# Latent attention: values held in the array in 64-column tiles, and transposes between the score chunks

## The diff under test

Five things change, all in the latent attention:

- The operands of the value product swap places: v (128 keys x 64 columns) is stationary, `t_probsT` (128 x 128) is moving. The result is transposed, 64 rows (dims) x 128 queries. Products of even k go to PSUM partitions 0 to 63, of odd k to 64 to 127, so the two halves of the array's columns are used in turn, and each half sums nine products. All 18 stand in one burst at the end of a step.
- ACT copies the 128 x 128 result to `t_oT` (`move_out`), and one matmul more (`add_halves`) with `t_oT` stationary and `t_halves` (two identities on top of each other) moving turns it back and adds the halves. It comes one unit later.
- The column of ones is not multiplied any more: the exponential sums its rows with `accum_out` into `t_sums`, and `normalise` adds those three numbers.
- The transposes of unit u-1 stand between the score chunks of unit u. The pieces of the exponential become 512, 1024 and 768 columns; the maximum takes each of the five chunks by itself.
- ACT moves groups 0 and 2, DVE groups 1, 3 and 4.

The diff, cut to its core (the end of each layer, which runs the same steps once more, is left out):

```diff
+class HalvedAttention(Attention):
...
+    def turn(self, pe, u, g, tiles, piece):
+        pe.wait_ge(self.exp_done, u.n * self.n_exp + (piece + 1))
+        if g >= 2 or not u.first:
+            pe.wait_ge(self.probsT_done[g % 2], u.n * self.per[g % 2] + g // 2)
+        self.core.hold(pe, "pe")
+        for i, (lo, width) in enumerate(tiles[4 * g:4 * g + 4]):
+            tr = self.nc.tensor.transpose(self.ps_t[g % 2][0:width, i, :], self.probs[:, u.p, lo:lo + width], self.ident[:, :])
+        tr.then_inc(self.turn_done, 1)
+    def multiply(self, pe, u, tiles, v_of):
+        if u.h == 0 and not u.first:
+            pe.wait_ge(self.out_done, u.q.n)
+            self.core.hold(pe, "pe")
+        for k, (lo, width) in enumerate(tiles):
+            if k % 4 == 0:
+                g = k // 4
+                pe.wait_ge(self.probsT_done[g % 2], u.n * self.per[g % 2] + (g // 2 + 1))
+                self.core.hold(pe, "pe")
+            half = slice(HD * (k % 2), HD * (k % 2) + HD)
+            mm = self.nc.tensor.matmul(self.ps_oT[half, :], v_of(k), self.probsT[0:width, k, :], start=(k < 2), stop=(k >= len(tiles) - 2))
+        mm.then_inc(self.value_done, 1)
+    def make_halves(self, dve):
+        self.nc.vector.tensor_tensor(self.halves[:, :], self.ident[:, 0:HD], self.ident[:, HD:P], ALU.add).then_inc(self.halves_done, 1)
+    def move_out(self, act, u):
+        act.wait_ge(self.value_done, u.n + 1)
+        if not u.first:
+            act.wait_ge(self.sum_done, u.n)
+        self.core.hold(act, "act")
+        self.nc.scalar.activation(self.oT[:, :], self.ps_oT, ACT.Copy).then_inc(self.oT_done, 1)
+    def add_halves(self, pe, u):
+        pe.wait_ge(self.oT_done, u.n + 1)
+        if u.first:
+            pe.wait_ge(self.halves_done, 1)
+        self.core.hold(pe, "pe")
+        self.nc.tensor.matmul(self.ps_o[:, u.h, :], self.oT[:, :], self.halves[:, :], start=True, stop=True).then_inc(self.sum_done, 1)
+    def normalise(self, dve, q):
+
+        dve.wait_ge(self.sum_done, q.n * UNITS + UNITS)
+        self.core.hold(dve, "dve")
...
-    pieces = [(0, 1024), (1024, 2048), (2048, n_keys)]
-    halves = [(0, 1536), (1536, n_keys)]
+    pieces = [(0, 512), (512, 1536), (1536, n_keys)]
+    piece_of = (0, 1, 1, 2, 2)
+    on_act = (0, 2)
...
                 def exp(u):
                     act.wait_ge(at.max_done, u.n + 1)
                     hold(act, "act")
-                    for lo, hi in pieces:
-                        nc.scalar.activation(at.probs[:, u.p, lo:hi], at.ps_s[:, lo:hi], ACT.Exp,
-                                             bias=at.stat[:, u.p:u.p + 1]).then_inc(at.exp_done, 1)
+                    for i, (lo, hi) in enumerate(pieces):
+                        nc.scalar.activation(at.probs[:, u.p, lo:hi], at.ps_s[:, lo:hi], ACT.Exp, bias=at.stat[:, u.p:u.p + 1],
+                                             accum_out=at.sums[:, u.q.p, u.h, i:i + 1]).then_inc(at.exp_done, 1)
 
                 def move(u):
-                    at.to_sbuf(act, "act", lambda o, i: nc.scalar.activation(o, i, ACT.Copy), u, 0, groups, tiles)
+                    for g in on_act:
+                        at.to_sbuf(act, "act", lambda o, i: nc.scalar.activation(o, i, ACT.Copy), u, g, groups, tiles)
 
                 def body(pair, before):
                     for u, last in units_of(pair, before):
                         if last:
                             move(last)
                         exp(u)
-                move(Unit(over_queries(act, body), UNITS - 1))
+                        if last:
+                            at.move_out(act, last)
+                move(last)
+                at.move_out(act, last)
...
-                def maximum(u):
-                    for i, (lo, hi) in enumerate(halves):
-                        dve.wait_ge(at.score_done, u.n * 2 + (i + 1))
-                        hold(dve, "dve")
-                        nc.vector.tensor_reduce(part[:, u.p, i:i + 1], at.ps_s[:, lo:hi], AX, ALU.max)
+                def maximum(u, c):
+                    lo, hi = chunks[c]
+                    dve.wait_ge(at.score_done, u.n * len(chunks) + (c + 1))
+                    hold(dve, "dve")
+                    nc.vector.tensor_reduce(part[:, u.p, c:c + 1], at.ps_s[:, lo:hi], AX, ALU.max)
+
+                def whole_maximum(u):
                     dve.drain()
                     nc.vector.tensor_reduce(at.stat[:, u.p:u.p + 1], part[:, u.p, :], AX, ALU.max, negate=True)\
                         .then_inc(at.max_done, 1)
 
-                def move(u):
-                    for g in range(1, groups):
-                        at.to_sbuf(dve, "dve", nc.vector.tensor_copy, u, g, groups, tiles)
+                def move(u, g):
+                    at.to_sbuf(dve, "dve", nc.vector.tensor_copy, u, g, groups, tiles)
 
                 def body(pair, before):
-                    for u, last in units_of(pair, before):
-                        maximum(u)
+                    for u, last, older in units_with_older(pair, before):
+                        maximum(u, 0)
                         if last:
-                            move(last)
-                            if u.h == 0:
-                                at.normalise(dve, last.q)
+                            move(last, 1)
+                        maximum(u, 1)
+                        if older and u.h == 1:
+                            at.normalise(dve, older.q)
+                        maximum(u, 2)
+                        if last:
+                            move(last, 3)
+                        maximum(u, 3)
+                        if last:
+                            move(last, 4)
+                        maximum(u, 4)
+                        whole_maximum(u)
...
-                def score(u):
-                    q = u.q
-                    if u.h == 0:
+                def score(u, c):
+                    q, (lo, hi) = u.q, chunks[c]
+                    if u.h == 0 and c == 0:
                         pe.wait_ge(at.q_in[q.p], same_parity(q, 16) + 16)
                         hold(pe, "pe")
-                    for c, (lo, hi) in enumerate(chunks):
-                        if not u.first and c in (0, 2, 4):
-                            pe.wait_ge(at.exp_done, u.n * 3 - 2 + c // 2)
-                            hold(pe, "pe")
-                        mm = nc.tensor.matmul(at.ps_s[:, lo:hi], qT[:, q.p, u.h, :], keys.kT[:, u.h, lo:hi], start=True, stop=True)
-                        if c in (2, 4):
-                            mm.then_inc(at.score_done, 1)
-                def values(u):
-                    at.turn_and_multiply(pe, u, u.first, tiles, groups, lambda k: keys.v[:, k, u.h, :])
+                    if not u.first and c in (0, 1, 3):
+                        pe.wait_ge(at.exp_done, u.n * 3 - 2 + piece_of[c])
+                        hold(pe, "pe")
+                    nc.tensor.matmul(at.ps_s[:, lo:hi], qT[:, q.p, u.h, :], keys.kT[:, u.h, lo:hi], start=True, stop=True)\
+                        .then_inc(at.score_done, 1)
+                def turn(u, g):
+                    at.turn(pe, u, g, tiles, piece_of[g])
+                def multiply(u):
+                    at.multiply(pe, u, tiles, lambda k: keys.v[:, k, u.h, 0:HD])
 
                 def body(pair, before):
-                    for u, last in units_of(pair, before):
-                        score(u)
+                    for u, last, older in units_with_older(pair, before):
+                        score(u, 0)
                         if last:
-                            values(last)
+                            turn(last, 0)
+                            turn(last, 1)
+                        score(u, 1)
+                        if older:
+                            at.add_halves(pe, older)
+                        if last:
+                            turn(last, 2)
+                        score(u, 2)
+                        if last:
+                            turn(last, 3)
+                        score(u, 3)
+                        if last:
+                            turn(last, 4)
+                        score(u, 4)
+                        if last:
+                            multiply(last)
```

More of the change, by code:

```diff
@@ L1452, in normalise, with __init__, accumulators @@
                                      self.rsum[:, :].unsqueeze(2).broadcast_to([P, UNITS, HD]), ALU.mult).then_inc(self.out_done, 1)
+class HalvedAttention(Attention):
+    def __init__(self, core, mem, name, score_banks, keys, n_exp):
+        super().__init__(core, mem, name, score_banks, keys, n_exp)
+        nc = core.nc
+        self.sums = mem.enter_context(nc.sbuf_tensor(f"{name}_sums", [P, 2, UNITS, n_exp], F32))
+        self.halves = mem.enter_context(nc.sbuf_tensor(f"{name}_halves", [P, HD], F32))
+        self.oT = mem.enter_context(nc.sbuf_tensor(f"{name}_oT", [P, P], F32))
+        self.ps_oT = self.ps_o[:, UNITS:, :].rearrange("p h e -> p (h e)")
```

(24 more changed lines are left out.)

17 lines of the change are left out of this document (11 added, 6 removed).

## The program it belongs to

```
def blocked_attention(q, k, v, scale):
    ...
    def one(qi):                      # 128 queries
        s = jnp.einsum('bqhd,bkhd->bhqk', qi, k).astype(jnp.float32) * scale
        p = jax.nn.softmax(s, -1).astype(v.dtype)
        return jnp.einsum('bhqk,bkhd->bqhd', p, v)
...
o_m = blocked_attention(qm, jnp.concatenate([kc, km], 1), jnp.concatenate([vc, vm], 1), MLA_SCALE)
```

## The kernel as it stood

| | |
|---|---|
| median of three runs | 9268.46 us |
| the profiled execution, its own time | 9300.09 us |
| its span | 9298.5 us |
| PE busy | 7547.5 us (81%) |
| DVE busy | 3564.2 us (38%) |
| ACT busy | 2086.6 us (22%) |
| mean granted TensorE clock | 0.905 |

### Profiler output for the unedited kernel

The page is one execution under the profiler, slowest core; times in us unless marked ns, Lnnn a source line. Parts: engine busy times, 40 slices in busy tenths (PEclk is TensorE's granted clock), DMA queues, the critical chain, the costliest instruction groups (busy, mean ns, idle before and its releaser), DMA issues. The chain is left out here.

```text
span 9298.5 us, 133378 instructions
## 1 busy us (share of the span) xinstructions
PE 7547.5 (81%) x48628; PEld 5407.3 (58%) x48628; DVE 3564.2 (38%) x5272; ACT 2086.6 (22%) x3584; POOL 2093.4 (23%) x1804
## 2 busy tenths in 40 slices
PE   7999677777388679999989995788773885799989
PEld 2444477677356357777444445777762663677764
DVE  0211244444444445444311113444444444444443
ACT  0111122222033222222111111222220432222221
POOL 0000367777300000000000006666672000000000
PEclk9999888999689789999999997877896997899999
DMA  6111100000300100000431111000003001000013
GB/s 220 52 44 46 38 21 20 20 20 20 83 21 14 36 24 8 9 8 7 163 109 44 45 42 33 20 20 20 20 16 91 14 12 43 16 10 7 10 59 122
DMA packets 387766, 378.88 MB, mean 41 GB/s; under 512 B 86294, under 2 KB 329494, under 8 KB 385998
## 3 DMA queue, kind: packets, MB, share of 16 engines
q1 hardware_dynamic: 360912, 295.42, 10.7%
q0 software_dynamic: 17552, 67.25, 2.2%
q10 hardware_dynamic: 8816, 8.96, 0.3%
HBM read 246.05 MB, written 134.41 MB: 41 GB/s over the span
## 5 line engine op out<-in xcount | busy, mean ns | idle before, releaser
L502 PE MATMUL a_ps_p<-a_w,a_hT 128*128 128x512 f32 (+1 forms) x3808 | 1607.9, 582 | 8.8 <-DVE a_hT L417 8.8
L502 PEld LDWEIGHTS a_ps_p<-a_w,a_hT 128*128 128x128 f32 x3808 | 719.6, 190 | 859.2 <-issue 859.2
L1414 PE MATMUL t_ps_o<-l_v_all,t_probsT 128*128 128x65 f32 x6912 | 889.3, 274 | 89.2 <-ACT t_probsT L1989 88.4
L1414 PEld LDWEIGHTS t_ps_o<-l_v_all,t_probsT 128*128 128x128 f32 x6912 | 830.7, 191 | 156.1 <-issue 130.2
L2036 PE MATMUL t_ps_s<-l_kT_all,t_qT 96*128 96x512 f32 (+1 forms) x1920 | 813.6, 572 | 49.6 <-issue 28.7
L2004 DVE TENSOR_REDUCE t_part<-t_ps_s 128x1 f32<-128x1536 f32 (+1 forms) x384 | 503.9, 1353 | 719.3 <-PE t_ps_s L2036 719.1
L2036 PEld LDWEIGHTS t_ps_s<-l_kT_all,t_qT 96*128 96x128 f32 x1920 | 361.2, 196 | 437.3 <-issue 437.1
L1437 DVE COPY t_probsT<-t_ps_t 128x512 f32<-128x512 f32 (+1 forms) x768 | 480.1, 625 | 310.7 <-PE t_ps_t L1402 301.6
L1139 PE MATMUL s_ps<-s_YT,s_X 128*128 128x128 f32 x2720 | 372.2, 294 | 262.0 <-DVE s_YT L1004 262.0
L802 POOL TENSOR_TENSOR s_lev<-s_Araw,s_wide 128x512 f32<-128x512 f32 x340 | 510.9, 1538 | 96.5 <-ACT s_Araw L875 96.5
L1985 ACT ACTIVATE t_probs<-t_ps_s,t_stat 128x1024 f32<-128x1024 f32 (+1 forms) x576 | 477.0, 899 | 167.5 <-DVE t_stat L2006 167.5
(11 more groups left out here) (287 smaller groups left out, 11745.6 us busy)
## 6 DMA issues: line engine op xcount, KB each, us to landing
s_raw<-feat_rwkv SPq DMA_DIRECT2D x68, 390.0 KB, 3.4
m_w<-w_mod SPq DMA_DIRECT2D x12, 2048.0 KB, 7.9
a_w<-w_in SPq DMA_DIRECT2D x12, 2048.0 KB, 18.6
feat_attn<-a_fT SPq DMA_DIRECT2D x34, 576.0 KB, 5.3
a_x<-stream SPq DMA_DIRECT2D x34, 512.0 KB, 3.4
e_x<-stream POOLq DMA_DIRECT2D x34, 512.0 KB, 6.2
e_mix<-mix_tok SPq DMA_DIRECT2D x34, 512.0 KB, 5.5
e_gates<-gate_tok SPq DMA_DIRECT2D x34, 512.0 KB, 6.3
```

Of the source, the lines that this page charges most:

```text
L502: mm = nc.tensor.matmul(ps_p[c % 4][:, 0:hi - lo], hT[:, k, :], w[:, k, lo:hi], start=(k == 0), stop=(k == KD - 1))
L1414: mm = self.nc.tensor.matmul(self.ps_o[:, h, :], self.probsT[0:width, k, :], v_of(k), start=(k == 0), stop=(k == len(tiles) - 1))
```

## On the chip

New time over old: 0.9571, so faster.

| | before | after | ratio, 95% interval |
|---|---|---|---|
| first timing, medians | 9263.51 us (4 runs, 9253.73 to 9343.0) | 8883.81 us (4 runs, 8817.47 to 8947.07) | 0.9571, 0.947 to 0.9673 |
| second timing | 9273.41 us (11 runs, 9221.3 to 9302.61) | 8865.70 us (6 runs, 8811.69 to 8949.74) | 0.9584, 0.954 to 0.9627 |

The first profiled execution of after took 8947.07 us, with a span of 8945.7 us. Forecast were 8900 us, with 8800 to 9060 around them. The ratios are those of the fast executions, which leave out the one of 8949.74 us; the medians by themselves give 0.9590 and 0.9560.

What follows compares the result with a forecast made beforehand. PE was taken to bound the step: its terms summed to 8.64 us, the period was taken as 8.65, saving 1.91 us x 192 units = 367 us from 9268.5, so 8901, called 8900 us, range 8800 to 9060.

Steps and rivals of the forecast that it cites:

- PE's sum: PE's work per latent attention unit, from scores to burst and mode changes, claimed to set the period: 8.64 us.
- changes of mode: Switches between whole-array and half-array products on PE: two a unit at 0.1 us each, 0.20 us.
- entries of scores after transposes: Score chunks that follow transposes on PE: four further entries a unit at 0.06 us each, 0.24 us.
- Two halves at once: Value burst on PE: both column halves of the array work simultaneously, 18 pairs x 0.113 = 2.03 us.
- Chain one: From a unit's last chunk over DVE and ACT to the next unit's first: 2.23 us, just hidden by the burst.
- the chains bound it: Rival: the waits over DVE and ACT, not PE, set the period; 9.1 us, time 8988 us, chance 0.19.
- Chain two: Round ACT, then PE from group 2 to the last chunk and back over DVE: 8.35 us, under PE's 8.64.
- Loop edges: Once an iteration PE has a 3.35 us issue gap, then ten slower score instructions; claimed unchanged, four edges per layer.
- Half the overlap: Rival on the burst: two deep, long streams hinder each other; burst 3.0 us, period 9.6, time 9085 us, chance 0.06.
- halves in turn: Rival on the burst: column halves do not overlap; 4.07 us, period 10.7, time 9290 us, chance 0.08.
- loads in the open: Rival on the burst: 128-row tile loads wait for the preceding matmul; 6.1 us, period 12.7, time 9675 us, chance 0.05.
- The clock of the stages: Rival: PE's granted clock in latent attention falls to 1.2 GHz, PE's sum 17.3 us throughout, chance 0.03; expected to stay 0.98.

Runs made afterwards that it cites:

- run 4: Changed kernel with DVE's copy of the last transpose group moved behind the last maximum and small reduction: period 8.34 us, own time 8875.25 us, timed ratio to before 0.9566.
- run 2: Changed kernel's order (transposes between chunks, one burst) with the value product of the kernel before: period 9.87 us, own time 9053.27 us.
- run 3: New value product in the order of the kernel before, transposes and products in turn by groups of four: period 10.13 us, own time 9268.02 us.
- run 1: Changed kernel with products 0 to 8 on the first column half and 9 to 17 on the second, not alternating: period 9.91 us, own time 9175.78 us.

## Review

### Why the prediction came out right, point by point

**PE's sum.** The mechanism was right and the sum 0.3 too high. Its terms, with what they measured (sizes from the step of run 4, where nothing waits):

| term | predicted | measured |
|---|---|---|
| scores | 3.92 | 3.86 (8 x 0.429 and 2 x 0.216) |
| transposes | 2.02 | 1.96 (18 x 0.109) |
| extra matmul | 0.23 | 0.17 |
| burst | 2.03 | 1.96 (18 x 0.109) |
| changes of mode | 0.20 | about 0.34 |
| entries of scores after transposes, and the rest | 0.24 | about 0.05 |
| sum | 8.64 | 8.34 |

The term that was most mis-sized is the entries, 0.05 where I had 0.24. In after a chunk goes from 3603.63 to the next instruction at 3604.49, 0.86 = 2 x 0.43, and eight transposes from 3602.75 to 3603.63, 0.88 = 8 x 0.11: no time is lost at that border. The weight loads of the score instructions start while the last transposes run. I had put a value in the middle of nothing and 0.11; the lower end was right.

The changes of mode cost more than 0.10 each: into the burst 0.09 (the short chunk's two instructions take 3608.01 - 3607.48 = 0.53 to the burst, where they are 0.43 of work) and some 0.05 at its first pair, out of it another 0.09 before the next score, and that score's two instructions take 0.96 instead of 0.86 (run 4, 3607.90 to 3608.86). The 0.09 on either side I had from the earlier trace rows; the 0.05 and the 0.10 I hadn't. Half of the 0.10 doesn't come from the mode: in run 2, whose burst is on the whole array, the first chunk takes 0.91 (3678.80 to 3679.71), and the prediction has that entry in its 3.92. What is left, 0.29 for two changes, is the 0.15 a passage of run 3. It makes up for a part of what the entries, the extra matmul and the pace had too much.

**Two halves at once.** Said: 18 pairs, first start to last about 2.0 us. Measured: 1.91. Taking the eight-instruction rows of the scans as the nearest was right for streams twice as deep and twice as long. Run 1 shows what makes it so.

**Chain one.** Said: 2.23 against 2.23, "it just fits". From the start of the last maximum to the next chunk it has 3610.21 - 3608.51 = 1.70, the sum of the same steps in the prediction, and the copy makes DVE 0.27 late where I had 0.25. Because PE's part was a little shorter than I had it, the chain sets the end by 0.05. So the rival "the chains bound it" is true as to the mechanism and false as to its price of 9.1: the reads end 0.09 after their activation, as in the earlier trace rows, and DVE was not 0.5 late.

**Chain two.** Said: 0.3 of slack against a period of 8.65. Measured: 0.25 against 8.39, so the chain is 8.14 long and not 8.35.

**Loop edges.** Said: kept. Measured, as the sum over a stage of what units take above the median period, its first units included: 29 us before, 24 after. (The loop runs five iterations, not the four named above: 24 units are written out ahead of it, 60 lie in it and 12 behind. Between five iterations it turns four times.) Timeline of PE in after at the first turn; the earlier trace rows is the second of before:

```profile
3714.49 2.05 PE L2140 MATMUL t_ps_s<-l_kT_all,t_qT 96*128 96x512 f32 x2 [3.49 <-issue]
3716.33 1.91 PE L1481 MATMUL t_ps_t<-t_ident,t_probs 128*128 128x128 f32 x8
```

The gap is 3.49 where it was 3.35, and the instructions behind it run at half pace as they did. The trace has the reason: the granted clock is 1.00 from 3700 to 3711, ahead of the gap, and 0.50, which is 1.2 GHz, from 3714.49 to 3718.00, when PE had done nothing for 3.49 us; before has 0.50 as well, from 3880.28 to 3884.60. So a turn costs the gap, and then another 1.7 us in the unit behind it (10.07 where the period is 8.39).

**The sum to the time.** Said: 1.91 x 192 = 367. Measured: 2.18 x 192 = 419 in steady units and 5 a stage at the turns, 10 in all. About 6 of that go again at the ends of the two layers, which I had left at nothing: from the last unit's first score to the stage's last matmul it takes 18.3 us where before has 17.3, though a steady unit is shorter by 2.18, and PE waits 2.16 us there for ACT's copy to `t_oT`, with no burst of the unit before to cover it. That makes the 423 in the stages. The medians differ by 380 in the first timing and 408 in the second. That the median of 8884 lies so near to 8900 is thus partly luck: the stages gained 56 us more than I had forecast, and in the profiled execution the scans took 70 us more than in that of before.

**The rivals.** At the prices that I gave them the last four lie above 9060, and their chances of 0.06, 0.08, 0.05 and 0.03 add up to 0.22, where I left out 0.19. Half the overlap, halves in turn and loads in the open fall with the burst of 2.19 us and with run 1. The clock of the stages stayed at 0.98.

### What to carry to other kernels

A product whose stationary side is 64 columns wide can run in pairs on the two column halves at the price of one, but only when neighbours in the program lie on different halves, and well only when many stand together: four pairs save 0.44 us and pay 0.30 for the two passages around them, eighteen save 1.96 and pay about 0.34. The burst then is the cover for the chain over the other engines, and its length is to be compared with that chain, which was what bound next here. And where one stage of a program varies by 80 us from execution to execution, read the stage that was changed by its own period.

### What the runs showed that I had not expected

- A full-depth pair (128 rows, 128 moving columns, 64 stationary columns each) starts 0.007 us apart, and the next pair 0.109 later, the same pace as one transpose of 128 columns. The loads of both halves are hidden in it.
- Instructions of the second half run ahead past those of the first half only near the change (run 1: 11 under way in 0.6 us where one half alone gives 8), by three instructions: the trace has a first start of the second half at 3602.318, and the first half's last four at 3602.313, 3602.422, 3602.531 and 3602.640. The order of the program still has to alternate.
- The score after a burst costs 0.1 more than its work, besides the 0.09 ahead of it; 0.05 of the 0.1 it costs after whole-array values too (run 2).
- In run 2 the gap is gone at three of the loop's four turns. Timeline of its PE at the first turn:

```profile
3684.70 4.13 PE L1550 MATMUL t_ps_o<-l_v_all,t_probsT 128*128 128x65 f32 x36
3688.67 1.08 PE L2154 MATMUL t_ps_s<-l_kT_all,t_qT 96*128 96x512 f32 x2
```

  No "issue" stands there and the granted clock stays at 1.00; the last turn, at 4057.73, still has a gap of 3.70 us. The units of a stage take only 7 us above their median in sum, where before has 29 and after 24. Run 1, whose burst is nearly as long (3.77 us), has gaps of 2.2 to 2.4 at all four turns and 17 us in sum, so a long burst alone does not hide it. What makes the difference was not tried and stays open; in after it would be worth up to 17 us a stage, an estimate from the 24 and the 7.
- The same scans take 1500 to 1582 us a layer, at a granted clock of 0.87 to 0.77, in executions of kernels whose scans are the same code; the changed kernel alone shows 1500 to 1571. What decides it from one execution to the next, no run here shows.
